# Compact 64-wide diagonal blocks, multiplied as 64x64 quarters, in two chunked recurrences

## The chip, the cores and the metric

The kernel runs on one core of a Trainium2 chip. The metric is the device time of one execution in microseconds (us). TensorE (PE) does the matrix products, VectorE (DVE), ScalarE (ACT) and GpSimd (POOL) the elementwise work, SyncE (SP) and ACT issue the transfers. Each engine works off its own list of instructions in the order in which the program wrote them, and semaphores tie the lists together.

## The reference, cut to what matters

The model is one block with two recurrent mixers side by side, cross attention and an MLP, and then a second block with two kinds of attention. 256 tokens, width 2048, all in f32. The change touches the two mixers only:

```python
# gated delta rule, 8 heads of width 128, chunks of 64 in the reference
M = where(strict, (kb @ kc.T) * gamma, 0)            # strictly lower triangular
sol = triangular_solve(M + eye, [vb, kb * exp(G)])   # unit lower triangular
v_new = U_c - W_c @ S
o = qd @ S + Aqk @ v_new
S = S * exp(gl) + kt.T @ v_new

# RWKV-7, 16 heads of width 64, token by token
S = S * w_t + (S @ a_t) b_t.T + v_t k_t.T
o_t = S @ r_t
```

## The kernel before

**Weights.** All large products stream their weights: SP loads 1 MB pieces, ACT rounds each half of one to a head (line 631), DVE takes the rest (line 638), and PE multiplies head by head, head by rest and rest by head (line 666 with 256 moving columns, line 669 with 512). One step of such a block is a *piece* of six matmuls. Four pieces use up one half, and a ring of four halves lies between the splits and PE.

**The mixers' stage.** While the pieces of the first projection (and of the cross attention's K and V) pass, two long dependent chains run beside them. `tensor_gdn` and its namesakes on the other engines do the delta rule for one head after the other, in PSUM banks 2 to 4. `tensor_rwkv` does RWKV for one pair of heads after the other, in banks 5 to 7. Both work on 128-token tiles. A pair of RWKV heads gives four systems (two heads, two tiles); each is a 128x128 matrix with two 64x64 blocks on its diagonal and zeros beside them. They stand in `gr` (grams), 128x128 each.

**Inverting by levels.** Both chains invert a unit triangular matrix by doubling. POOL or DVE masks the matrix to one level (`lv`, lines 1289, 1294, 1670, 1674), PE multiplies it with the inverse so far (step y: line 1109 for the delta rule, 1367 for RWKV), ACT copies that out of PSUM (1190, 1487), PE multiplies with the inverse from both sides (step z: 1115 and 1116; in RWKV two steps, z on line 1375 and zt on line 1382), and DVE adds the result to the inverse and its transpose (1248; 1601 and 1604). The delta rule does levels 1 to 6 on 128x128 matrices, RWKV levels 1 to 5, both with full 128x128 matmuls. Around this stand the grams (1355, 1356, masked on 1589), a turn (1360 and 1102), and in RWKV the products nv, xa, uv and within (1387, 1391, 1396, 1415, 1416).

**What sets the order.** A string per engine, `ORDER["mixers"]`, read by `walk`: b is one piece, r the next step of RWKV, g the next step of the delta rule, a number repeats. PE does exactly this sequence, and waits where a step's input isn't there. After the last piece of the V block the operand is replaced by the mixers' output, and the output projection begins.

An f32 matmul leaves two records in the trace, each with its own weight load; a transpose leaves one. In a shape such as `128*64 128x128` the first part is the weights (rows*columns), the second the moving operand.

Of the kernel before, what the change touches and what calls it, by code (L numbers as in the profile page):

```python
# [15 lines left out]
P = 128  # L16
# [14 lines left out]
RW_H, RW_D, RW_C = 16, 64, 64  # L31
RW_W = RW_H * RW_D
# [15 lines left out]
def _columns():  # L48
    at, out = 0, {}
    for name, n in (("ident", P), ("blockones", P), ("le", P), ("gt", P), ("gdn_mask", 2 * P),  # L50
                    ("level", 7 * P), ("rw_mask", 4 * P), ("headsel", 2), ("reset", T), ("na_mask", 64)):
        out[name] = (at, n)
        at += n
    return out, at
# [12 lines left out]
def constants():  # L67
# [3 lines left out]
    def put(name, a):  # L71
# [8 lines left out]
    put("level", np.stack([((i >> l + 1) == (j >> l + 1)) & ((i >> l) % 2 == 1) & ((j >> l) % 2 == 0)  # L80
                           for l in range(7)], 1) * 1.0)
    same = i // RW_C == j // RW_C
    put("rw_mask", np.stack([same & (j < i), same & (j <= i)] * 2, 1) * 1.0)
# [82 lines left out]
def pieces(b):  # L166
# [15 lines left out]
            "26bg17bg13b3r75br6br3br2brb4r4br2br2b2r2br3b3r2b2r2br2b2rbr2br3b2rbrbr2brbr3brbr3brb2r20b2r5b2r9br27"  # L182
            "br3br4b2r2b3r4br5bgbr2gb3r2b2g2rbgr2bgrgrgrgbgrgrgrbgrgrg2rgrbgrbgrbgrbrbgb2grbgrgr9bg19b3gb2rb2r12b"
            "g5bgbg13bg2bgrbg2bg2bg2bgbg3bgrbg4bgbg5bgbrg2bgbrg2r2g2rgbg3brbgr2br3g2r2b3rbgbg3r2bg2brgrgrgrgbgrg2"
            "rgrbgrbgrbgrbrbgrbgrgrbg2bgb2gbgb2rbgb2r7bgbr2b3g3br2br2bgbg2bg2rb3rg2bgbgrbgrbg3rgb3rg2rgrg2rgrgrgb"
            "2rgrgbrgbr2gbrgbrgbr2br3b2rg4b3g2b2rb2rbg2bgbg4bg3bgbg2bgbg2bgbg2bg2bg2bg2bg2bg2bgbgbg2b2g2bgbrg4br2"
            "brg3b2rg3r2g3br2br2gb3rgb3rgb3rgb3rgrgb2rgrgbrgrbgrbgrbgr2brg2rgbgbg2bgbg2r2g2rg6br5br3bgbr4b2rg3r2g"
            "3br2br2gb3rgb3rgb3rgb3rgrgb2rgrgbrgrbgrbgrbgr2brg2rgbgbg4b2rg2r2gbgbg5br6brbg3br2b3g2rbrb2rg3bgbrbgr"
            "2b3rg2b3rgb3rg3rgbrg2rbrgbrgrbgrbgrbgbgrbgrb2rg2bgbgb2gb2rgbgb2r8brbg5br2br2b2rb3r3brbrb3rb3rb3rb3rb"
            "rb2r2brbrbrbrbrbrbrb2r6br33b"  # L190
        ),
        "scalar": (
            "sk6sksk2g3srsgsr2sksk7sksk7sksks3rsrs4r2s3rsrsrkyskyrsyr3ysr2yr2s3r3srkrsk2ysysysys2ysys3rsrksk2ysys"
            "2ysysysys4rskysk2y2r2yrs2ygsygrsgrgrgs4gr2grgsgrgrg2rgs3gsgrgkrsk2ysys2ysysysygs2gsrk2rskysy3gysy2gs"
            "2ysysysgrgskg3rskygyrsygysygys2ysgsgrg2r3gs2rgs2grk3ygryskgy2g2ygyrs2grgrg2rgs2grsgr2gs2gs3rsrgs2gks"
            "k4rgs4g3rs2grsg2rgrgrgrg3rgs4g2srgrs2gks3k5g2s2gsgsgsgsgsgkgs2kg2k3rg3krg4k3rgrsg3r2gsrgr2gs2g2rgrgr"
            "gs3r2gsgrgrs4gsrk3rs3kgs4r2sg3r2gsrgr2gs2g2rgrgrgs3r2gsgkrgrs3kgs3g3rsrgs4r2s3g2rsr3gsgrkrs3krgrg2rg"
            "s3r2gs2gsrgrgs3gs3rsrsks3k2rs2rs2r2srs2rs2rsrks3k2rsr3srsr2sks3k7sks3k7sks3k"
        ),
        "vector": (  # L200
            "4sk4sgrsr2srgsrgrg20srsrs6rs5rs5rs7r2syryrsyrsyryryrysy2rsrs2rs2rs2rs4rysyrysyry2syrysy2rs3rsrsysyry"
            "syrysysysy3rs5rs5rsryrsryry4rsy2sr2gr2gs2r3g2r2gs2rgr2g2rg2rsrgrs2g3rgrysygysygysysysygrs2rs2r2g3rsy"
            "sygysygsysygysygsgrs5rgsrygsyrygrsyrygsyrysyg3rsg4rs2rg3r2gr2gs2grsr2grygrygrsyry3grsrgr2g2rg2rsrgrg"
            "4rs2rgrsr2g3rgrsgrsgrg6rs3r2g2rsgrg2rs2r3g5rsrgsg4rg2rg2rgrgrsrg2r2grgsrgsrgrg4rs2rgrg2rgs2gs2gsgsgs"
            "gsgsgsgsr2krg2k2rgkrkrg2r2k4rg3rg2rg2rgs6r2gs2grsr3g6rgrsgrg2rg2rsrg4rg2rsrg5rsr2g2rs3rg4rsrg2rsrg2r"
            "g2rs6r2gs2grsr3g6rgrsgrg2rg2rsrg4rg2rs3rsrg3r2gs2rg4rs3rgrsrg2rgrs4r2grgs2rg2rs3grs5rg3rsgrg2rgsrg2r"
            "srg5rgrsrgrg3rsrgsg3rg2rs5rs3rs4rs2rs4r2s3rs4rs2r2s2rs2rs2rs4rs2rsrs3r17s"
        ),
        "gpsimd": (
            "13rgrgrgrgr5gr4gr4g3rgrgrg2r6grgr2g2rgr2g2rgrgr2gr8grg3r2g2rg2r5g2rg3r2g2rg2r5g2rg2r2grg3rgr4grg9r"  # L210
# [125 lines left out]

def half_tile(x):
    return x.rearrange("p a t -> p (a t)")


class Program:
# [97 lines left out]
    def gdn_tiles(self, take):  # L439
# [7 lines left out]
        self.ma = take("m_a_T", NT, 2, P)  # L447
        self.xq, self.yy = take("inverse", 2, NT, P), take("level_product", NT, P)
        self.g_st, self.rr, self.g_qs = take("state", P), take("rhs", P), take("q_state", P)

    def rw_tiles(self, room, take):
# [13 lines left out]
        self.gr = take("grams_T", 4, 4, P)  # L465
# [24 lines left out]
    def semaphores(self):  # L490
# [47 lines left out]
        self.g_act = marks("gdn_scalar", "le", "gamma", "sq", "tail", "k_T", "q_T", "kb_T", "x0", *levels(7, "yc"),  # L538
# [523 lines left out]
    def tensor_gdn(self, h):  # L1062
# [38 lines left out]
        for i in range(NT):  # L1101
            m = pe.transpose(b0[:, i * P:(i + 1) * P], self.xq[:, 1, i, :], ident)
        inc(m, "x0")
        for l in range(1, 7):
# [8 lines left out]
            for i in range(NT):  # L1113
                if l < 6:
                    pe.matmul(b2[:, i * P:(i + 1) * P], self.xq[:, 1, i, :], self.yy[:, i, :], start=True, stop=True)  # L1115
# [1229 lines left out]
```

## Time and profile before

| what | value |
|---|---|
| median of 3 runs | 2629.84 us (2628.52 to 2636.08) |
| the profiled execution | 2623.84 us |
| its span, first to last instruction | 2622.2 us |
| PE busy | 2480.1 us, 95% of the span |
| DVE, ACT, POOL busy | 1429.3, 1088.7, 208.7 us |
| mixers' stage with its pieces | about 30 to 934 us |

A row of the timeline gives the start, the time until the end of the last of the merged records, the engine, line and operation, output and inputs, shapes and the number of records. Since a matmul's record holds its way through the array, two records overlap; the pace is read from start to start. A group's row gives busy time, the mean of one, and idle time before it with its releaser.

### The profile page before, as it was taken

How to read it: one execution, taken by the hardware profiler on the slowest of the kernel's cores; microseconds unless marked ns; L12 is line 12 of the kernel's file. 1: busy time of each engine (PE TensorE's matmuls, PEld its weight loads, DVE VectorE, ACT ScalarE, POOL GpSimd, SP SyncE). 2: the span in 40 equal slices, each digit the busy share in tenths (PEclk: the TensorE clock that was granted, in tenths of full speed). 3: DMA queues.
4: the chain of work that ended last, by engine and by line, in shares of the span. 5: the costliest groups of instructions: out<-in, count | busy, mean ns of one | idle time of the engine just before them, and what ended most of it. 6: DMA issues, size and time to landing. Idle time of an engine off the chain costs nothing.

```text
span 2622.2 us, 38786 instructions
## 1 busy us (share of the span) xinstructions
PE 2480.1 (95%) x16714; PEld 2241.9 (85%) x16714; DVE 1429.3 (55%) x1956; ACT 1088.7 (42%) x1602; POOL 208.7 (8%) x208
## 2 busy tenths in 40 slices
PE   6999999989999988988899999999999899999995
PEld 6999999988898777986798898897897798889874
DVE  4478686665666444334544444444444445556566
ACT  5434343343343334333444344344443444445442
POOL 0010212322221000000000010000010000000001
PEclk9999999999999999999999999999999999999998
DMA  6535353352334574333455565565565455566643
GB/s 232 174 115 179 106 169 98 90 160 74 98 114 136 167 266 161 126 116 126 148 161 188 182 179 191 177 185 185 179 190 177 153 175 179 174 188 177 177 151 122
DMA packets 233319, 415.86 MB, mean 159 GB/s; under 512 B 28409, under 2 KB 49404, under 8 KB 231740
## 3 DMA queue, kind: packets, MB, share of 16 engines
q1 hardware_dynamic: 213708, 385.75, 46.6%
q10 hardware_dynamic: 19440, 27.64, 3.0%
q8 instruction: 131, 2.15, 0.3%
q14 instruction: 40, 0.33, 0.0%
HBM read 402.77 MB, written 18.44 MB: 161 GB/s over the span
## 4 chain that ended last, share of the span: by engine, by line
PE 86%; DVE 7%; ACT 3%; issue 2%; DMA 1%; ACTq 0%; SPq 0%; POOL 0%; DVEq 0%; POOLq 0%
PE bank L666 42%; PE bank L669 27%; ACT weights_head L631 2%; DVE weights_rest L638 2%; PE bank L757 1%; PE bank L1367 1%; PE bank L1382 1%; PE bank L1375 1%; PE bank L1109 1%; PE bank L1116 1%; PE bank L1115 1%; DVE h L714 1%; PE bank L1705 1%; PE bank L1799 1%; PE bank L1792 1%
## 5 line engine op out<-in xcount | busy, mean ns | idle before, releaser
L638 DVE TENSOR_TENSOR weights_rest<-weights_raw,weights_head 128x1024 fp32r<-128x1024 f32 (+1 forms) x696 | 851.8, 1225 | 921.6 <-ACT weights_head L631 920.6
L631 ACT ACTIVATE weights_head<-weights_raw 128x1024 fp32r<-128x1024 f32 (+1 forms) x696 | 734.2, 1056 | 1074.0 <-PE bank L666 571.8
L666 PE MATMUL bank<-operand_head,weights_head 128*128 128x256 f32 x3248 | 948.5, 292 | 16.8 <-issue 7.2
L666 PE MATMUL bank<-operand_rest,weights_head 128*128 128x256 f32 x3248 | 920.6, 283 | 0.0
L666 PE MATMUL bank<-operand_head,weights_rest 128*128 128x256 f32 x3248 | 920.5, 283 | 0.0
L666 PEld LDWEIGHTS bank<-operand_head,weights_head 128*128 128x128 f32 x3248 | 624.2, 192 | 38.1 <-issue 22.8
L666 PEld LDWEIGHTS bank<-operand_rest,weights_head 128*128 128x128 f32 x3248 | 624.7, 192 | 0.7
L666 PEld LDWEIGHTS bank<-operand_head,weights_rest 128*128 128x128 f32 x3248 | 623.7, 192 | 0.0
L669 PE MATMUL bank<-weights_head,operand_head 128*128 128x512 f32 x640 | 258.6, 404 | 26.4 <-issue 11.5
L669 PE MATMUL bank<-weights_rest,operand_head 128*128 128x512 f32 x640 | 253.4, 396 | 0.0
L669 PE MATMUL bank<-weights_head,operand_rest 128*128 128x512 f32 x640 | 252.9, 395 | 0.0
L669 PE MATMUL bank<-weights_head,mlp_hidden_head 128*128 128x512 f32 x512 | 203.2, 397 | 4.3 <-DVE h L714 4.3
L669 PE MATMUL bank<-weights_rest,mlp_hidden_head 128*128 128x512 f32 x512 | 202.3, 395 | 0.0
L669 PE MATMUL bank<-weights_head,mlp_hidden_rest 128*128 128x512 f32 x512 | 202.3, 395 | 0.0
L669 PEld LDWEIGHTS bank<-weights_head,operand_head 128*128 128x128 f32 x640 | 122.5, 191 | 61.8 <-issue 21.8
L669 PEld LDWEIGHTS bank<-weights_head,operand_rest 128*128 128x128 f32 x640 | 122.5, 191 | 26.6
L669 PEld LDWEIGHTS bank<-weights_rest,operand_head 128*128 128x128 f32 x640 | 122.7, 192 | 24.0
L669 PEld LDWEIGHTS bank<-weights_head,mlp_hidden_head 128*128 128x128 f32 x512 | 96.0, 188 | 31.9 <-DVE weights_rest L638 9.2
L669 PEld LDWEIGHTS bank<-weights_head,mlp_hidden_rest 128*128 128x128 f32 x512 | 96.0, 188 | 23.3
L669 PEld LDWEIGHTS bank<-weights_rest,mlp_hidden_head 128*128 128x128 f32 x512 | 96.1, 188 | 22.7
L2308 POOL TENSOR_TENSOR mlp_relu<-mlp_relu 128x512 f32<-128x512 f32 x32 | 35.3, 1102 | 625.2 <-ACT mlp_relu L706 625.2
L1248 DVE TENSOR_TENSOR gdn_inverse<-gdn_inverse,bank 128x512 f32<-128x512 f32 (+1 forms) x48 | 30.8, 641 | 45.2 <-PE bank L1116 45.0
(356 smaller groups left out, 2216.8 us busy)
## 6 DMA issues: line engine op xcount, KB each, us to landing
weights_raw<-in_w_in_dram SPq DMA_DIRECT2D x120, 1024.0 KB, 5.4
weights_raw<-in_mlp_w_up_dram SPq DMA_DIRECT2D x64, 1024.0 KB, 5.5
weights_raw<-in_mlp_w_down_dram SPq DMA_DIRECT2D x64, 1024.0 KB, 5.0
weights_raw<-in_w_out_dram SPq DMA_DIRECT2D x32, 1024.0 KB, 5.1
weights_raw<-in_xattn_wk_dram SPq DMA_DIRECT2D x16, 1024.0 KB, 6.1
weights_raw<-in_xattn_wv_dram SPq DMA_DIRECT2D x16, 1024.0 KB, 5.5
weights_raw<-in_xattn_wq_dram SPq DMA_DIRECT2D x16, 1024.0 KB, 5.1
weights_raw<-in_xattn_wo_dram SPq DMA_DIRECT2D x16, 1024.0 KB, 5.0
```

The costliest lines, as they stand in the source:

```text
L631: self.act.activation(head, raw, ACT.Copy).then_inc(self.head_made, 1)
L638: self.dve.tensor_tensor(rest, raw, head.bitcast(F32), ALU.subtract).then_inc(self.rest_made, 1)
L666: m = pe.matmul(bank[:, o:o + T], w[:, k, c * P:(c + 1) * P], x[:, kt, :], **kw)
L669: m = pe.matmul(bank[:, :], x[:, kt, g * P:(g + 1) * P], w[:, k, :], **kw)
L714: i = self.dve.tensor_tensor(part, part, self.ps[g][:, :], ALU.add)
L757: m = self.pe.matmul(bank[:, c * T + t * P:c * T + (t + 1) * P], x[:, t, ct * P:(ct + 1) * P], by(t), start=True, stop=True)
L1109: m = pe.matmul(b1[:, i * P:(i + 1) * P], self.lv[:, l % 2, i, :], self.xq[:, 0, i, :], start=True, stop=True)
L1115: pe.matmul(b2[:, i * P:(i + 1) * P], self.xq[:, 1, i, :], self.yy[:, i, :], start=True, stop=True)
L1116: m = pe.matmul(b2[:, (2 + i) * P:(3 + i) * P], self.yy[:, i, :], self.xq[:, 1, i, :], start=True, stop=True)
L1248: inc(dve.tensor_tensor(x, x, b2[:, lo * 2 * P:4 * P], ALU.subtract), f"q{l}")
L1367: m = pe.matmul(bx[:, n * P:(n + 1) * P], self.lvr[:, l % 2, n, :], self.xr[:, n, :], start=True, stop=True)
L2308: pool.tensor_tensor(r, r, r, ALU.mult).then_inc(self.m_pool, 1)
```

## The change

Matrices with 64-wide diagonal blocks no longer keep their zeros. `gr`, the masks, the levels and the inverses are 64 columns wide: rows 0 to 63 hold the upper block, rows 64 to 127 the lower one. Each product of two such matrices is two matmuls, one on rows and columns 0 to 63 of the array and one on 64 to 127. RWKV's grams are computed one 64x64 block and one head at a time (16 matmuls with 128 moving columns for eight with 256), z and zt become one step with one add on DVE. The delta rule does levels 1 to 5 on the blocks; its level 6, which joins the two blocks of a tile, becomes two steps y6 and z6 of one quarter per tile, and the full matrix is put together in `qf` for the two solves. All elementwise steps shrink with the matrices. The four strings of the mixers are new; those of the attention and everything after the mixers' stage are as before. Line numbers of the changed kernel are marked where they are used.

```diff
@@ the constants
-                    ("level", 7 * P), ("rw_mask", 4 * P), ...
+                    ("level", 6 * C), ("rw_mask", 4 * C), ("ident_c", C), ...
@@ ORDER["mixers"]["tensor"], the last line of each
-            "rb2r2brbrbrbrbrbrbrb2r6br33b"
+            "rbrbrbrbrbrbrbrbrbrb2r2brbrbrbrbrbrbrb2r6brb"
@@ tensor_gdn
-        for l in range(1, 7):
+        for l in range(1, 6):
             yield f"y{l}"
...
             for i in range(NT):
-                m = pe.matmul(b1[:, i * P:(i + 1) * P], self.lv[:, l % 2, i, :], self.xq[:, 0, i, :], start=True, stop=True)
+                for r in (row_half(0), row_half(1)):
+                    m = pe.matmul(b1[r, i * C:(i + 1) * C], self.level[l % 2][r, i, :], self.xq[r, 0, i, :], start=True, stop=True)
...
+        yield "y6"
+        pe.wait_ge(*V.at("m_off", h))
+        pe.wait_ge(*V.at("q5", h))
+        for i in range(NT):
+            m = pe.matmul(b1[low, i * C:(i + 1) * C], self.m_off[up, i, :], self.xq[up, 0, i, :], start=True, stop=True)
+        yield "z6"
+        pe.wait_ge(*A.at("yc6", h))
+        for i in range(NT):
+            m = pe.matmul(b2[up, i * C:(i + 1) * C], self.yy[low, i, :], self.xq[low, 1, i, :], start=True, stop=True)
@@ tensor_rwkv
-        for n, a, i, c in both:
-            yield f"gr{n}"
-            pe.matmul(bank[:, 0:2 * P], self.b_T[c, i * P:(i + 1) * P], rhs, start=True, stop=True)
-            inc(pe.matmul(bank[:, 2 * P:4 * P], self.k_T[c, i * P:(i + 1) * P], rhs, start=True, stop=True), f"gr{n}")
+        for k in range(2 * NT * 2):
+            s, i, kind = k // 4, k // 2 % 2, k % 2
+            cols, x = slice(i * P + s * C, i * P + (s + 1) * C), (self.b_T, self.k_T)[kind]
+            for a, (c, bank) in enumerate(zip(halves, (by, bz))):
+                m = pe.matmul(bank[halves[s], (2 * i + kind) * P:(2 * i + kind + 1) * P], x[c, cols], ar[c, i, :, halves[s]],
+                              start=True, stop=True)
...
+            yield f"z{l}"
+            pe.wait_ge(*A.at(f"yc{l}", q))
             if l < 5:
-                yield f"z{l}"
                 for n in range(4):
-                    m = pe.matmul(by[:, n * P:(n + 1) * P], self.qr[:, n, :], self.yr[:, n, :], start=True, stop=True)
-                inc(m, f"z{l}")
-            yield f"zt{l}"
+                    for r in halves:
+                        pe.matmul(by[r, n * C:(n + 1) * C], self.qr[r, n, :], self.yr[r, n, :], start=True, stop=True)
             for n in range(4):
-                m = pe.matmul(bz[:, n * P:(n + 1) * P], self.yr[:, n, :], self.qr[:, n, :], start=True, stop=True)
-            inc(m, f"zt{l}")
+                for r in halves:
+                    m = pe.matmul(by[r, (4 + n) * C:(5 + n) * C], self.yr[r, n, :], self.qr[r, n, :], start=True, stop=True)
+            inc(m, f"z{l}")
@@ scalar_gdn
+        for r in (row_half(0), low):
+            a = act.activation(self.qf[r, :, r], self.xq[r, 1, :, :], ACT.Copy)
@@ vector_rwkv
-            if l < 5:
-                inc(dve.tensor_tensor(xr[:, :, :], xr[:, :, :], sys4(by), ALU.add), f"x{l}")
-            inc(dve.tensor_tensor(qr[:, :, :], qr[:, :, :], sys4(bz), ALU.add), f"q{l}")
+            inc(dve.tensor_tensor(self.xqr[:, lo:2 * T], self.xqr[:, lo:2 * T], by[:, lo:2 * T], ALU.add), f"q{l}")
```

PE's list where both chains are in their levels, at the middle of the stage; 1375 and 1382 are RWKV's z and zt, 1367 its y, 1109 the delta rule's y, 1115 and 1116 its z. Before, the steps follow each other with no piece in between:

```order
L1375 MATMUL bank<-rw_rkv_tanh_or_inverse 128x128 x4
L1382 MATMUL bank<-rw_rkv_tanh_or_inverse 128x128 x4
L1109 MATMUL bank<-gdn_inverse,gdn_gamma_or_m_level 128x128 x2
L1367 MATMUL bank<-rw_rkv_tanh_or_inverse,rw_decays_or_m_level 128x128 x4
L1115 MATMUL bank<-gdn_level_product,gdn_inverse 128x128
L1116 MATMUL bank<-gdn_inverse,gdn_level_product 128x128
```

The same place now; 1128 and 1130 are the delta rule's z, 1426 and 1429 RWKV's z, 1122 the delta rule's y, 676 a piece:

```order
L1130 MATMUL bank<-gdn_inverse,gdn_level_product 64x64 x2
L676 MATMUL bank<-operand_head,weights_head_57 128x256
L676 MATMUL bank<-operand_rest,weights_head_57 128x256
L676 MATMUL bank<-operand_head,weights_rest_55 128x256
...
L1426 MATMUL bank<-rw_rkv_tanh_or_inverse 64x64 x8
L1429 MATMUL bank<-rw_rkv_tanh_or_inverse 64x64 x8
L1122 MATMUL bank<-gdn_inverse,gdn_gamma_or_m_level 64x64 x4
```

A piece of full-width matmuls now stands between two groups of quarters. The last pair of RWKV, before; a row of z, zt and y between two pieces (669):

```order
L669 MATMUL bank<-weights_head_58,operand_rest 128x512
L1375 MATMUL bank<-rw_rkv_tanh_or_inverse 128x128 x4
L1382 MATMUL bank<-rw_rkv_tanh_or_inverse 128x128 x4
L1367 MATMUL bank<-rw_rkv_tanh_or_inverse,rw_decays_or_m_level 128x128 x4
L669 MATMUL bank<-weights_head_59,operand_head 128x512
```

And now, with y on line 1419 and the pieces on line 679:

```order
L679 MATMUL bank<-weights_head_60,operand_rest 128x512
L1419 MATMUL bank<-rw_rkv_tanh_or_inverse,rw_decays_or_m_level 64x64 x8
L679 MATMUL bank<-weights_head_57,operand_head 128x512
L679 MATMUL bank<-weights_rest_55,operand_head 128x512
L679 MATMUL bank<-weights_head_57,operand_rest 128x512
...
L1426 MATMUL bank<-rw_rkv_tanh_or_inverse 64x64 x8
L1429 MATMUL bank<-rw_rkv_tanh_or_inverse 64x64 x8
```

Each step of the last pair now has a piece of its own behind it, and one piece is left after the last step where 33 were left before.

## Rows read from the trace of the kernel before

**Rows 1.** The page's first part: busy us (share of the span) xinstructions.
```profile
PE 2480.1 (95%) x16714; PEld 2241.9 (85%) x16714; DVE 1429.3 (55%) x1956; ACT 1088.7 (42%) x1602; POOL 208.7 (8%) x208
```

**Rows 2.** Busy time by stretch; columns as in the first line.
```profile
core 0: us, PE busy (x) PEld busy (x) DVE busy (x) ACT busy (x) POOL busy (x), PEclk, DMA share, GB/s
30.00:905.00 875.00, 856.73 (x6583) 796.80 (x6584) 566.53 (x1004) 363.58 (x690) 160.98 (x154) 1.00 0.41 132
```

**Rows 3.** PE's waits, 30 to 905 us: us in total, times, longest.
```profile
PE bank L1360 <- DVE rw_rkv_tanh_or_inverse L1596: 4.0, 6, 1.3
PE bank L813 <- DVE operand_rest L838: 3.9, 4, 2.4
...
PE bank L669 <- ACT rw_kv_out L706: 0.3, 1, 0.3
```

**Rows 4.** PE's groups by line, 30 to 905 us: xrecords | busy, mean ns.
```profile
L1367 PE MATMUL bank<-rw_rkv_tanh_or_inverse,rw_decays_or_m_level 128*128 128x128 f32 x320 | 44.0, 281 | 1.3 <-DVE rw_rkv_tanh_or_inverse L1601 1.1
L1355 PE MATMUL bank<-rw_a_r_T,rw_b_T 64*128 64x256 f32 x64 | 17.3, 413 | 0.0
L1391 PE MATMUL bank<-rw_rkv_tanh_or_inverse,rw_k_a_natural 128*64 128x128 f32 x64 | 5.3, 285 | 0.0
L1360 PE MATMUL bank<-constants,rw_rkv_tanh_or_inverse 128*128 128x128 f32 x32 | 5.2, 285 | 4.0 <-DVE rw_rkv_tanh_or_inverse L1596 4.0
```

**Rows 5.** Timeline of PE, one level of the last pair: start, us, line, shapes, xrecords.
```profile
837.29 0.48 PE L669 MATMUL bank<-weights_head,operand_head 128*128 128x512 f32 x1
...
838.75 1.05 PE L1375 MATMUL bank<-rw_rkv_tanh_or_inverse 128*128 128x128 f32 x8
839.63 1.06 PE L1382 MATMUL bank<-rw_rkv_tanh_or_inverse 128*128 128x128 f32 x8
840.74 1.13 PE L1367 MATMUL bank<-rw_rkv_tanh_or_inverse,rw_decays_or_m_level 128*128 128x128 f32 x8
841.62 0.48 PE L669 MATMUL bank<-weights_head,operand_head 128*128 128x512 f32 x1
```

**Rows 6.** Timeline of PE, the grams of the last pair, which use half the rows.
```profile
825.28 0.70 PE L1355 MATMUL bank<-rw_a_r_T,rw_b_T 64*128 64x256 f32 x2
825.82 0.59 PE L1356 MATMUL bank<-rw_a_r_T,rw_kd_T 64*128 64x256 f32 x2
826.34 0.50 PE L669 MATMUL bank<-weights_head,operand_head 128*128 128x512 f32 x1
...
827.93 0.71 PE L1355 MATMUL bank<-rw_a_r_T,rw_b_T 64*128 64x256 f32 x4
828.47 0.61 PE L1356 MATMUL bank<-rw_a_r_T,rw_kd_T 64*128 64x256 f32 x4
828.91 0.59 PE L1355 MATMUL bank<-rw_a_r_T,rw_b_T 64*128 64x256 f32 x2
829.34 0.59 PE L1356 MATMUL bank<-rw_a_r_T,rw_kd_T 64*128 64x256 f32 x2
```

**Rows 7.** Timeline of PE, half-column weights (1421) between full-width matmuls.
```profile
878.69 0.39 PE L1415 MATMUL bank<-rw_v_b_natural,rw_grams_T 128*128 128x64 f32 x2
878.91 0.39 PE L1416 MATMUL bank<-rw_k_unit_or_u,rw_grams_T 128*128 128x64 f32 x2
879.23 0.66 PE L1421 MATMUL bank<-rw_states,rw_a_r_T 128*64 128x128 f32 x8
879.81 0.50 PE L669 MATMUL bank<-weights_head,operand_head 128*128 128x512 f32 x1
880.15 0.39 PE L669 MATMUL bank<-weights_rest,operand_head 128*128 128x512 f32 x1
```

**Rows 8.** Timeline at 859.15 us, loads and matmuls of line 1391 only.
```profile
859.15 0.34 PE L1391 MATMUL bank<-rw_rkv_tanh_or_inverse,rw_k_a_natural 128*64 128x128 f32 x2
...
859.15 0.20 PEld L1391 LDWEIGHTS bank<-rw_rkv_tanh_or_inverse,rw_k_a_natural 128*64 128x64 f32 x4
```

**Rows 9.** Groups of DVE, ACT and POOL in the levels, 30 to 905 us.
```profile
L638 DVE TENSOR_TENSOR weights_rest<-weights_raw,weights_head 128x1024 fp32r<-128x1024 f32 x168 | 208.0, 1239 | 111.2 <-ACT weights_head L631 110.8
L1604 DVE TENSOR_TENSOR rw_rkv_tanh_or_inverse<-rw_rkv_tanh_or_inverse,bank 128x512 f32<-128x512 f32 x40 | 27.3, 684 | 11.1 <-PE bank L1382 10.7
L1487 ACT ACTIVATE rw_rkv_tanh_or_inverse<-bank 128x512 f32<-128x512 f32 x40 | 23.8, 596 | 75.1 <-PE bank L1367 74.0 <-DVE silu_out L884 1.1
L1190 ACT ACTIVATE gdn_level_product<-bank 128x256 f32<-128x256 f32 x48 | 18.3, 381 | 54.7 <-PE bank L1109 54.5
L1601 DVE TENSOR_TENSOR rw_rkv_tanh_or_inverse<-rw_rkv_tanh_or_inverse,bank 128x512 f32<-128x512 f32 x32 | 21.9, 685 | 38.8 <-PE bank L1375 38.8
```

**Rows 10.** RWKV's last turn, and the end of the stage on PE.
```profile
L1427 PE MATMUL bank<-constants,lora x16: 270/272/330, 210.2 to 888.2; 128*128 128x128 f32 x16
...
934.14 0.39 PE L669 MATMUL bank<-weights_head,operand_rest 128*128 128x512 f32 x1
938.98 0.77 PE L669 MATMUL bank<-weights_head,operand_head 128*128 128x512 f32 x1 [4.45 <-issue]
```

More of the change, by code:

```diff
@@ L79, in constants @@
     put("gdn_mask", np.stack([j < i, j <= i], 1) * 1.0)
[L80 to L83, printed above, removed]
+    r, t = np.arange(P)[:, None] % C, np.arange(C)[None, :]
+    put("level", np.stack([((t >> l + 1) == (r >> l + 1)) & ((t >> l) % 2 == 1) & ((r >> l) % 2 == 0)
+                           for l in range(6)], 1) * 1.0)
+    put("rw_mask", np.stack([r < t, r <= t] * 2, 1) * 1.0)
+    put("ident_c", (r == t) * 1.0)
     put("headsel", (j // RW_D == np.arange(2)[None, :]) * 1.0)
@@ L334, in two, with row_half @@
     return bank[:, 0:n * P].rearrange("p (a c) -> p a c", a=n)
+def row_half(s):
+    return slice(C * s, C * (s + 1))
 def half_tile(x):
@@ L1150, in scalar_gdn @@
         b0, b1, b2 = self.ps[2:5]
-        hs, ss = self.hs, self.g_ss
+        hs, ss, low = self.hs, self.g_ss, row_half(1)
+        blocks = lambda bank: bank[:, 0:NT * C].rearrange("p (i c) -> p i c", i=NT)
         if h == 0:
@@ L1386, in tensor_rwkv @@
         for n, a, i, c in both:
-            m = pe.matmul(bx[:, n * RW_D:(n + 1) * RW_D], gr[:, n, 2, :], self.vb_n[:, i, c], start=True, stop=True)
+            for r in halves:
+                m = pe.matmul(bx[r, n * C:(n + 1) * C], gr[r, n, 2, :], self.vb_n[r, i, c], start=True, stop=True)
         inc(m, "nv")
@@ L1390, in tensor_rwkv @@
         for n, a, i, c in both:
-            m = pe.matmul(by[c, i * P:(i + 1) * P], self.ka_n[:, 2 + i, c], self.qr[:, n, :], start=True, stop=True)
+            for r, bank in zip(halves, (by, bz)):
+                m = pe.matmul(bank[c, i * C:(i + 1) * C], self.ka_n[r, 2 + i, c], self.qr[r, n, :], start=True, stop=True)
         inc(m, "xa")
@@ L1395, in tensor_rwkv @@
         for n in range(4):
-            m = pe.matmul(bz[:, n * RW_D:(n + 1) * RW_D], self.qr[:, n, :], self.nv[:, n, :], start=True, stop=True)
+            for r in halves:
+                m = pe.matmul(bx[r, n * C:(n + 1) * C], self.qr[r, n, :], self.nv[r, n, :], start=True, stop=True)
         inc(m, "uv")
@@ L1495, in scalar_rwkv @@
             act.wait_ge(*self.gate_pe.at("turned"))
-        inc(act.activation(self.xa_T[:, :], by[:, 0:T], ACT.Copy), "xac")
+        by_row = self.xa_T[:, :].rearrange("p (i s c) -> p s i c", i=NT, s=2)
+        for s, bank in enumerate((by, bz)):
+            a = act.activation(by_row[:, s, :, :], bank[:, 0:P].rearrange("p (i c) -> p i c", i=NT), ACT.Copy)
+        inc(a, "xac")
         yield "uc"
         act.wait_ge(*E.at("uv", q))
-        inc(act.activation(self.ur[:, :, :], quarter(bz), ACT.Copy), "uc")
+        inc(act.activation(self.ur[:, :, :], quarter(bx), ACT.Copy), "uc")
         yield "oc"
```

232 lines of the change are left out of this document (129 added, 103 removed).

## The prediction

> **What bounds the kernel now.** I read the page's busy times first: PE works in 95% of the span, DVE in 55%, ACT in 42% [rows 1]. The change touches the mixers' stage alone, so I cut that out, 30 to 905 us: PE is busy for 856.7 of 875 us at the full granted clock, DVE for 566.5, ACT for 363.6, and the DMA engines have a share of 0.41 [rows 2]. Then PE's waits in this stretch: 13 rows, 4.0 us the longest and 0.3 the shortest, sum 18.7 us [rows 3]. So the stage is bound by how long PE takes for its list, and not by the two dependent chains, which the pieces cover. A saving on PE is worth its full length; one on DVE, ACT or POOL is worth nothing by itself. The profiled execution took 2623.84 us, 6.0 below the median 2629.84; I make the sum against the former and add the 6.0 at the end.
>
> **What PE's list costs, before.** A full-width f32 group of four matmuls leaves eight records; z starts at 838.75 and zt at 839.63 [rows 5], so 0.88 us for eight, 0.11 each. The 576 changed f32 matmuls of RWKV's y, z, zt, nv, uv and within (320 records for y's 160 [rows 4]) are 1152 records, its 32 transposes 32 [rows 4]; the delta rule's y and z are 272 matmuls, 544 records, its transposes 16. Together 1744 x 0.11 = 191.8 us. A moving side of 64 columns isn't cheaper there: line 1415's two records at 878.69 are followed by line 1416's at 878.91 [rows 7], again 0.11 each, as for 128. RWKV's grams: two records of 256 columns take 0.43 to 0.44 us (828.91 to 829.34 [rows 6]), 0.215 each. 64 matmuls, so 128 records, 27.5 us if in single file. But eight of them pass in 0.98 us where two heads' grams, on different rows of the array, stand side by side (827.93 to 828.91 [rows 6]), so a pair saves 0.86; PE's list has six such pairs, which leaves 22.3. xa (line 1391, 64 records [rows 4]) uses half the columns, two at a time: 64 x 0.108 / 2 = 3.5. Sum 217.6 us.
>
> **What it costs now: the quarters.** 1280 quarter matmuls in RWKV (x0 64, y 320, z 576, nv, xa and uv 64 each, within 128) and 544 in the delta rule (x0 32, y 160, z 320, y6 and z6 16 each) are 3648 records. No 64x64 matmul is in the trace, so I bound one. Time in the array goes with the moving columns (0.215 for 256, and line 1421's eight records of 128, two at a time, start 0.055 apart: 0.66 us less the 0.27 of the last, over seven gaps [rows 7]), so 64 columns are 0.054. The load of 64 columns goes as fast: four loads span 0.20 us, of which the last takes 0.14 [rows 8], two groups of two, about 0.055 apart. In single file a record would cost 0.054, two at a time 0.027. Which of them? On different rows [rows 6] and on different columns matmuls do overlap: two records of line 1391 stand within one row of 0.34 us, where one lasts about 0.32 [rows 8]. The two quarters of a pair differ in both. I take 0.031, near the low end, since the nearest rows both show overlap, and a little above it because no row shows 32 short records on end: 3648 x 0.031 = 113 us, with 1.7 more for y6 and z6, which use one quarter alone. The grams become 256 records of 128 columns, two heads at a time: 256 x 0.108 / 2 = 13.8. Sum 128.5.
>
> **What it costs now: the switches.** This is the term that the diff doesn't show. Going from full-width to half-width matmuls and back empties the array and loads weights with nothing behind them. Line 1416's second record starts at 879.02, full width would go on at 879.13; line 1421's eight records need 0.43, the first matmul of 669 another 0.23, which makes 879.79; the second one starts at 880.15 [rows 7]. One visit costs 0.35 us. I counted PE's list: 116 stretches that aren't full width before, 256 now, since almost every step of both chains has become one, with a piece behind it. 140 x 0.35 = 49 us. Inside the stretches 30 more changes from one kind of tiling to another, at less than half a visit, 5 us. Sum 54. A delta-rule step y alone loses by it: eight records of quarters, 0.25, and a visit, 0.35, against four full records, 0.44; RWKV's joined z gains, 1.0 and 0.35 against 1.76.
>
> PE's list: 128.5 + 54 - 217.6 = **-35 us**.
>
> **Work on the other engines.** Two adds per level on DVE (0.684 and 0.685) become one of the same width, the copy of y on ACT (0.596) half as wide (0.381 is the row of that width), the delta rule's likewise [rows 9]. RWKV's DVE work falls by some 5 us per pair; the delta rule gains two small copies per head on ACT (qf) and three masking steps on DVE, each under 0.7. All of it lies beside PE and I cost it at nothing. The cover for this is the pieces. At the stage's end it was thick: RWKV's last turn starts at 888.2, the last V matmul at 934.14 [rows 10], 46 us of 33 pieces; now one piece of 1.4 us follows it. The turn still needs three DVE steps after it, some 1.3 us, and the first two splits of the output projection's operand stand before the wait for them, so I cost the end at nothing too. What was spare there has been spent as cover between the steps: a piece behind each.
>
> **Waits.** I leave the 18.7 us as they are. In the last pair zt's records end at 840.69 and y starts at 840.74 [rows 5]; z's own add, 0.685 [rows 9], lay beside zt. Now z and zt end together, and the 0.68 of the one add plus two handovers fall into one piece of 0.72 (six at 0.12) and its switch. That is about even.
>
> So 2623.84 - 35 = 2589 for the profiled execution, and **2595** for the median.
>
> **Rivals.**
> *Quarters in single file.* If the two quarters of a pair don't overlap, a record costs 0.054: 197 us for 113, so 35 less becomes 47 more, 2677. It decides from 0.041 a record on (150 us over 3648). For it: rows 6 show the overlap with each head in a bank of its own, and in rows 8 both halves share rows; nothing shows two row groups writing one bank at once, which nearly all quarters now do. Against it: they write different partitions, as the column halves of line 1391 do.
> The Trainium skill, page "TensorEngine Tiling (Array Packing)", section "Gotcha 1: PSUM Pressure", states that different row tiles cannot access one PSUM bank at the same time. By that rule this rival's time holds; the trace neither bears it out nor excludes it.
> The Trainium skill, page "TensorE: Matmul & The Clock Gate", section "Back-to-back issue gap", gives 62 ns per matmul where the sequencer decodes in microcode. By it 3648 records are an estimated 226 us, and the kernel would be slower by about 78. The trace speaks against it, with the 0.055 us from start to start of line 1421 [rows 7].
> *The chains become the bound.* With one piece between dependent steps, 72 handovers from z to y (8 pairs x 4, 8 heads x 5) are about even. 0.3 us lost at each is 22 us; and where a split of 1.24 us [rows 9] stands on DVE ahead of the add, say at one in five, another 15. PE's waits would go from 18.7 to some 50: 2615 to 2632. For it: the cover at the end is gone. Against: all engine steps got shorter.
> *Better than that.* Two quarters at the full 0.027 save another 15 us, and shorter steps may take up to 8 of the waits: 2572 to 2580.
>
> **How the numbers follow.** Forecast, 2582 to 2612: 58%. Better: 10%. The chains: 17%, half of it within 0.3% or 7.9 us of the present time, about what a measurement of this kernel can tell from no change, and half faster. Quarters near single file: 11%, of which 2 near no change. The rest, 4%, is that the new lists collide somewhere I did not cost, split between same and slower. Faster 0.77, same 0.12, slower 0.11. For 8 in 10 the range goes from 2572 to 2640: the low end takes in 0.027 a record, the high end the chains and a record of 0.043.
>
> **What would show it.** After: 64x64 records in pairs that start within 0.02 us and eight pairs in about 0.5 us confirm the quarter term; 16 records in 0.9 refute it. A full-width matmul that starts some 0.15 after the last quarter and a second one 0.33 later confirm the switch. PE's waits in the stage near 19 us confirm the cover; waits on DVE's add ahead of y, or on ACT's copy ahead of z, make it the chains. After the stage nothing may differ.

## The result, and the profile after

The changed kernel takes **2541.89 us** (median of 4 runs, 2540.06 to 2550.75) against 2629.52 (2628.52 to 2636.08): a ratio of 0.967, 95% interval 0.965 to 0.969, 87.6 us faster. The prediction said 2595, 35 us faster, with a range from 2572. So the sign was right and the size was not: 53 us are missing from its sum. The profiled execution took 2542.27 us, its span is 2541.0. Six of the 53 are no part of the kernel: the prediction made its sum from the profiled execution of before (2623.84), arrived at 2589 and added the 6.0 us between that execution and the median; after, profile and median lie 0.4 apart. Profile against profile, 2542 stands against 2589: 47 are missing.

The page's first part, as in [rows 1]:

```profile
PE 2414.0 (95%) x18682; PEld 2155.6 (85%) x18682; DVE 1367.8 (54%) x1933; ACT 1076.8 (42%) x1626; POOL 163.9 (6%) x200
```

The whole difference lies in the mixers' stage. Before, V's last matmul starts at 934.14 [rows 10]; now (timeline of PE after) it starts at 852.87, 81.3 us earlier, and the idle 4.45 us behind it have not changed:

```profile
852.87 0.40 PE L679 MATMUL bank<-weights_head,operand_rest 128*128 128x512 f32 x1
857.72 0.47 PE L679 MATMUL bank<-weights_head,operand_head 128*128 128x512 f32 x1 [4.45 <-issue]
```

From there to the end of the span it is 1688 us in both. Busy time from 30 us to V's last matmul, first of before, then of after (columns as in [rows 2]):

```profile
30.00:934.14 904.14, 885.60 (x6709) 820.37 (x6710) 579.92 (x1015) 376.06 (x703) 160.98 (x154) 1.00 0.42 135
```

```profile
30.00:852.87 822.87, 818.99 (x8677) 732.86 (x8678) 515.46 (x988) 362.65 (x725) 116.13 (x146) 1.00 0.46 148
```

PE's busy time falls by 66.6 us, its idle time from 18.5 to 3.9, by 14.7. PE's waits in the stage, as in [rows 3], are now these; lines 1360, 1367, 1091 and 1086 have none left, and mem_quarter's line (813, now 823) has 0.7 of 3.9:

```profile
PE bank L676 <- DVE weights_rest L648: 2.7, 1, 2.7
PE bank L1128 <- ACT gdn_level_product L1219: 1.1, 1, 1.1
PE bank L1390 <- DVE rw_b_T L1637: 0.9, 1, 0.9
PE bank L823 <- DVE operand_rest L848: 0.7, 1, 0.7
```

One level of the last pair on PE, as in [rows 5]:

```profile
805.81 0.39 PE L679 MATMUL bank<-weights_head,operand_rest 128*128 128x512 f32 x1
806.12 0.68 PE L1426 MATMUL bank<-rw_rkv_tanh_or_inverse 64*64 64x64 f32 x16
806.64 0.63 PE L1429 MATMUL bank<-rw_rkv_tanh_or_inverse 64*64 64x64 f32 x16
807.20 0.50 PE L679 MATMUL bank<-weights_head,operand_head 128*128 128x512 f32 x1
807.54 0.39 PE L679 MATMUL bank<-weights_rest,operand_head 128*128 128x512 f32 x1
...
808.47 0.40 PE L679 MATMUL bank<-weights_head,operand_rest 128*128 128x512 f32 x1
808.80 0.68 PE L1419 MATMUL bank<-rw_rkv_tanh_or_inverse,rw_decays_or_m_level 64*64 64x64 f32 x16
809.41 0.50 PE L679 MATMUL bank<-weights_head,operand_head 128*128 128x512 f32 x1
```

z with its 32 records takes 1.39 us from the last piece record to the next (805.81 to 807.20), y with 16 takes 0.94 (808.47 to 809.41): 16 records are 0.45 us, 0.028 each. That is about half of the 0.054 that the prediction had for single file, so two at a time. The second piece record stands 0.34 behind the first (807.20, 807.54), as forecast. The joined add of this level on DVE:

```profile
807.32 0.69 DVE L1657 TENSOR_TENSOR rw_rkv_tanh_or_inverse<-rw_rkv_tanh_or_inverse,bank 128x512 f32<-128x512 f32 x1 [0.80 <-PE bank L1429]
```

It ends at 808.01, and y starts at 808.80: 0.79 us to spare.

### The profile page after: what moved, and what is told of

Same layout as the page of the kernel before. It is cut to its first block, busy times and chain, and to the rows that moved or that the text cites. A ratio compares the mean times of both kernels' runs of the same rounds, so it can differ in the third digit from the quotient of the medians.

```text
span 2541.0 us, 42707 instructions
## 1 busy us (share of the span) xinstructions
PE 2414.0 (95%) x18682; PEld 2155.6 (85%) x18682; DVE 1367.8 (54%) x1933; ACT 1076.8 (42%) x1626; POOL 163.9 (6%) x200
## 4 chain that ended last, share of the span: by engine, by line
PE 88%; DVE 5%; ACT 3%; issue 2%; ACTq 0%; SPq 0%; DMA 0%; POOL 0%; DVEq 0%; POOLq 0%
PE bank L676 46%; PE bank L679 28%; ACT weights_head L641 2%; DVE weights_rest L648 2%; PE bank L767 1%; PE bank L1419 1%; PE bank L1429 1%; PE bank L1426 1%; PE bank L1845 1%; DVE h L724 1%; PE bank L1758 1%; PE bank L1860 1%; PE bank L1852 1%; PE bank L1745 1%; PE bank L1128 1%
## 5 line engine op out<-in xcount | busy, mean ns | idle before, releaser
L676 PE MATMUL bank<-operand_head,weights_head 128*128 128x256 f32 x3248 | 952.1, 293 | 14.4 <-issue 5.4
L1657 DVE TENSOR_TENSOR rw_rkv_tanh_or_inverse<-rw_rkv_tanh_or_inverse,bank 128x512 f32<-128x512 f32 (+1 forms) x40 | 25.4, 634 | 39.4 <-PE bank L1429 39.4
```

The costliest lines, as they stand in the source:

```text
L676: m = pe.matmul(bank[:, o:o + T], w[:, k, c * P:(c + 1) * P], x[:, kt, :], **kw)
```

## The experiments

"Stage" is the time from 30 us to V's last matmul, with PE's busy and idle time in it, read from one profiled execution as in the two rows above. Ratios, with 95% intervals, are against the kernel before as it was timed beside each group of runs: 2629.52 for after, 2626.79 for e1 to e4, 2629.49 for e5 to e8, 2629.44 for e9 to e12. So medians of different groups can be off against each other by some 3 us.

| kernel | median us | ratio | stage | busy | idle |
|---|---|---|---|---|---|
| before | 2629.52 | | 904.1 | 885.6 | 18.5 |
| after | 2541.89 | 0.967 (0.965 to 0.969) | 822.9 | 819.0 | 3.9 |
| e1_quarters_old_order | 2595.45 | 0.988 (0.986 to 0.991) | 877.4 | 825.6 | 51.9 |
| e2_full_new_order | 2627.58 | 1.000 (0.999 to 1.001) | 901.0 | 889.4 | 11.6 |
| e3_single_file | 2583.44 | 0.984 (0.982 to 0.985) | 864.4 | 860.2 | 4.2 |
| e4_slower_add | 2545.21 | 0.969 (0.968 to 0.971) | 826.6 | 821.0 | 5.7 |
| e5_before_levels_apart | 2623.99 | 0.997 (0.996 to 0.999) | 898.4 | 880.7 | 17.7 |
| e6_after_levels_apart | 2543.84 | 0.968 (0.966 to 0.969) | 826.0 | 821.8 | 4.2 |
| e7_quarters_old_order_two_adds | 2559.82 | 0.974 (0.973 to 0.975) | 843.1 | 819.0 | 24.1 |
| e8_rwkv_quarters_only | 2557.21 | 0.973 (0.971 to 0.974) | 839.7 | 831.2 | 8.4 |
| e9_more_visits | 2575.88 | 0.980 (0.979 to 0.982) | 854.3 | 850.1 | 4.2 |
| e10_quarters_twice | 2623.79 | 0.998 (0.997 to 0.999) | 903.0 | 899.1 | 3.8 |
| e11_full_twice | 2769.05 | 1.054 (1.052 to 1.056) | 1050.1 | 1037.1 | 13.0 |
| e12_x0_on_vector | 2533.76 | 0.964 (0.962 to 0.966) | 814.0 | 809.5 | 4.4 |

### Arithmetic or order: e1 and e2

The change has two halves, new arithmetic and a new order. Each was run with the other's old half. e1 takes the changed kernel with the order strings of before; PE's z step is split where zt stood:

```
                     pe.matmul(by[r, n * C:(n + 1) * C], self.qr[r, n, :], self.yr[r, n, :], ...)
+            yield f"zt{l}"
```

> The changed kernel's arithmetic (quarters, joined add, level 6 apart) under the order of before: PE issues z's first half where z stood and the second where zt stood, and the joined add stands where zt's add stood. Counted on PE's list, 174 visits to matmuls that are not full width, against 95 before and 235 after. Theory 1, the list: PE's own time falls by 100 us for the records (221 full-width and gram us become 120, at the 0.029 us per quarter record that the trace of after shows) and rises by 79 x 0.34 = 27 for the visits, so -73 against before. What remains is the stalls. If the shorter steps alone took the stalls of before away (some 28 us), this kernel runs at 2525 to 2535, faster than the changed one. If it is the new order that took them away, they stay or grow, because in the old order dependent steps of the chains stand next to each other with no piece between: 2555 if they stay at some 30 us, 2580 to 2600 if each shortened step is less cover for the next.

Measured: 2595.45. That is the worse end of what was expected of the order. PE's waits in its stage (us in total, times, longest):

```profile
PE bank L1419 <- DVE rw_rkv_tanh_or_inverse L1662: 33.8, 29, 2.4
PE bank L1402 <- ACT rw_v_b_natural L1526: 5.1, 7, 0.9
PE bank L822 <- DVE operand_rest L847: 3.9, 4, 2.4
```

Two thirds of its 51.9 us of idle time is y waiting for the joined add: 1.2 us each time, since in the old order nothing stands between zt and y. Such a wait also costs more than its length. Busy time around one of them (one stretch a row; the third figure from the end is the granted clock):

```profile
825.00:827.00 2.00, 0.05 (x2) 0.08 (x3) 1.81 (x2) 0.00 (x0) 0.00 (x0) 1.00 0.00 0
827.00:828.00 1.00, 1.00 (x17) 0.88 (x17) 0.00 (x0) 0.03 (x1) 0.00 (x0) 0.58 0.00 0
828.00:830.00 2.00, 2.00 (x5) 1.61 (x6) 0.00 (x0) 0.35 (x1) 0.00 (x0) 0.50 0.03 8
```

After nearly 2 us without a matmul the clock is granted at half, 1.2 GHz, for some 3 us, and PE's busy time there buys half the work. e1 has seven such spells in its stage, 24 us in all, worth up to 12 us of work. In the stages of before and after the granted clock is 1.00 throughout.

e2 is the other half: full-width matmuls and two adds, in the new order, with z and zt in one step of PE and the four grams in two banks:

```
-            yield f"gr{n}"
-            bank, rhs = (by, bz, bx, by)[n], half_tile(ar[c, i, :, :])
+            if n == 0:
+                yield "gr"
+            bank, rhs = (by, bz, by, bz)[n], half_tile(ar[c, i, :, :])
```

> The arithmetic of before (full-width matmuls, two adds per level) under the changed kernel's order: z and zt in one step of PE, the four grams in one step and in two banks, the two adds in one step of DVE. 87 visits that are not full width, against 95. The grams' two banks cost a stall of about 1 us in each of 8 pairs. If the new order by itself took the stalls away (28 us), it runs 20 to 25 us faster than before: 2605 to 2612. If the stalls went because the steps became shorter, they stay or grow with the second add in the chain (32 levels x 0.68 us): 2635 to 2660.

Measured: 2627.58, no difference from before; neither expectation. Idle time does fall by 6.9 us, but waits for the grams' banks are 3.1 of what is left:

```profile
PE bank L1359 <- DVE rw_grams_T L1594: 3.1, 3, 1.1
```

And twice, each time behind a wait of 1.0 to 1.2 us for such a bank, PE runs at half clock for some 7 us, which costs up to 7 us of work together. In this stretch the mean is 0.66, with 0.50 from 863 to 868; before's is 1.00 over the whole stage:

```profile
860.00:870.00 10.00, 8.85 (x25) 6.34 (x24) 6.15 (x7) 0.27 (x1) 1.78 (x1) 0.66 0.13 50
```

So the old arithmetic, as measured with these bank waits and this clock, gains nothing from the new order; the new arithmetic with its joined add gains 31 us without it (2626.79 in that comparison to 2595.45) and 88 with it.

### The joined add: e7 and e4

e7 is e1 with the add taken apart again. z's half has its own bank and its own add, and y waits for that alone:

```
+                inc(m0, f"x{l}")
                 yield f"zt{l}"
...
-            pe.wait_ge(*(A.at("x0", q) if l == 1 else V.at(f"q{l - 1}", q)))
+            pe.wait_ge(*(A.at("x0", q) if l == 1 else V.at(f"x{l - 1}", q)))
```

> Quarters under the old order as in the run above, but with the add taken apart again in RWKV: z's half is added right behind z, in its own bank, while PE does zt's half, and y waits for that add alone. In that run PE waited 33.8 us in 29 waits for the joined add. If the joined add under an order without a piece between zt and y is the reason, most of these waits go: some 0.2 to 0.4 us stay at each of 32, since zt's half now lasts about 0.5 us, so 2568 to 2578. If it is the shorter steps by themselves that cover too little, whichever add y waits for, it stays above 2585.

Measured: 2559.82, better than either expectation. The wait ahead of y falls from 33.8 us to 2.7:

```profile
PE bank L1419 <- DVE rw_rkv_tanh_or_inverse L1663: 2.7, 5, 0.8
```

The joined add was the reason. So the quarters alone, with two adds and the old order, are worth 70 us of the 88; the new order and the joined add together bring the other 18. Quarters with two adds in the new order were not run, so what the joined add costs or saves there is not shown. How much longer the add could be under the new order is told by e4, which puts one more DVE operation ahead of each add:

```
+            inc(dve.tensor_scalar(self.xqr[:, lo:2 * T], self.xqr[:, lo:2 * T], 1.0, None, ALU.mult), f"d{l}")
+            mine(f"d{l}")
```

> The changed kernel, with one more DVE operation in each level of both chains: a multiplication by one of the same operands, ahead of the joined add, which waits for it. 40 in RWKV and 40 in the delta rule, 0.4 to 0.7 us each with the handover, all of it between z's end on PE and the next y. If the piece between dependent steps is cover to spare, less than 8 us slower: up to 2550. If the handovers are about even, as the prediction had it, nearly all is lost on PE: 30 to 50 us slower, 2570 to 2590.

Measured: 2545.21, 3.3 us over the changed kernel (6 by the two ratios). The operations are there, 28.7 us of them (DVE's groups of e4; x times, busy, mean ns):

```profile
L1659 DVE TENSOR_SCALAR rw_rkv_tanh_or_inverse<-rw_rkv_tanh_or_inverse 128x512 f32<-128x512 f32 (+1 forms) x40 | 16.2, 405 | 34.7 <-PE bank L1431 34.7
L1288 DVE TENSOR_SCALAR gdn_inverse<-gdn_inverse 128x256 f32<-128x256 f32 x40 | 12.5, 313 | 20.3 <-PE bank L1130 20.3
```

PE's stage grows by 3.8, and y now shows a wait at 8 of the 32 levels of RWKV in which it needs the joined add:

```profile
PE bank L1421 <- DVE rw_rkv_tanh_or_inverse L1661: 1.7, 8, 0.3
```

What stands between dependent steps is cover to spare, though not everywhere. In e4's trace y starts within 0.15 us of the add's end at 14 of the 32 levels, which is as soon as it ever does, so there it waited for the add. In the trace of after y never starts sooner than 0.28 us behind it, and at half of the levels 0.78 or later.

### The prices of PE's list: e9, e10, e11

e9 puts a pair of identity quarters behind each of 70 early pieces:

```
+            if 58 <= self.pieces_done < 128:
+                for r in (row_half(0), row_half(1)):
+                    pe.matmul(self.ps[4][r, 0:C], self.c("ident")[r, r], self.c("ident")[r, r], ...)
```

> The changed kernel with 70 more visits: behind 70 pieces early in the stage, where PE runs pieces back to back, stands one pair of 64x64 quarters of the identity (four records) into a bank that nobody reads. Two steps of the list are priced by it. If a visit costs the 0.34 us that single steps of the trace show beyond their records, this is 70 x (0.34 + 4 x 0.029) = 32 us slower than the changed kernel, 2572 to 2576. If a visit is in truth cheaper, since part of it hides behind loads of weights, and this is why the list shrank by more than forecast: 0.2 a visit would give 2563 or less.

Measured: 2575.88, and PE's busy time is 31.1 us longer, 0.444 a visit. Less four records of 0.029 it is **0.33 us**. On the timeline (start, us) the quarters stand 0.21 behind the last piece record and the second piece record 0.23 behind the first, where 0.12 is the pace:

```profile
121.22 0.28 PE L676 MATMUL bank<-operand_head,weights_rest 128*128 128x256 f32 x1
121.43 0.33 PE L683 MATMUL bank<-constants 64*64 64x64 f32 x4
121.69 0.39 PE L676 MATMUL bank<-operand_head,weights_head 128*128 128x256 f32 x1
121.92 0.28 PE L676 MATMUL bank<-operand_rest,weights_head 128*128 128x256 f32 x1
122.03 0.28 PE L676 MATMUL bank<-operand_head,weights_rest 128*128 128x256 f32 x1
```

e10 issues each quarter of y and z twice (`for i in (0, 0, 1, 1)` for `range(NT)`, the same for the four heads' systems):

> The changed kernel with each quarter of y and z issued twice, pair by pair, into the same place: 1376 matmuls, 2752 records more, and not one visit more. At 0.029 us a record 80 us slower than the changed kernel, 2620 to 2624. At the prediction's 0.031 it would be 2627. If PE's time for the quarters lay partly in waits that other work sets, part of it would be hidden: below 2610.

Measured: 2623.79, 81.9 us over the changed kernel; PE's busy time grows by 80.1, **0.0291 us a record**, and idle stays at 3.8. e11 does the same to the full-width matmuls of before:

> The kernel before with each full-width matmul of y, z and zt issued twice: 720 matmuls, 1440 records more. At 0.1115 us a record, the pace inside a step, 160 us slower than before, 2785 to 2790; the waits between zt and y stay. If a full-width record costs more in the place where it stood (0.12, which would explain 15 us of the gain that the list leaves open), 2800.

Measured: 2769.05, 139.5 us over before, less than both expectations. The stage grows by 146.0, where 1440 records at 0.1115 are 160.6. So 14.6 us that PE spent waiting before are filled by the added work. Idle time shows 5.5 of them (18.5 to 13.0). The other 9 lay inside what the rows call busy. Both come from one profiled execution each, so they are good to a few us.

### Waits that look busy: e5 and e6

Here the matmuls of the levels read the identity, and PE waits for nobody within the levels:

```
-            pe.wait_ge(*A.at(f"yc{l}", h))
-                    pe.matmul(b2[r, i * C:(i + 1) * C], self.xq[r, 1, i, :], self.yy[r, i, :], ...)
+                    pe.matmul(b2[r, i * C:(i + 1) * C], ident[r, r], ident[r, r], ...)
```

> The kernel before, with the matmuls of y, z and zt of both mixers reading the identity instead of the chain's tiles, so that PE waits for no other engine within the levels (it still waits at their start and behind the last one); ACT, DVE and POOL do as many operations as before, on constants. What the levels compute is left out. The theory that splits the 88 us into a shorter list (about 51) and stalls that went (some 28, half of them hidden under the ends of records) expects the part of the stalls that lies in the levels to vanish: 8 to 15 us faster than before, 2612 to 2619. If the whole gain were list, and the levels' waits only the 1 to 2 us that PE's rows of waits give to lines 1367 and 1109, the time stays within 3 us of before.

> The same for the changed kernel: quarters of the levels, and the two steps of level 6, read the identity; what the levels compute is left out. Both theories expect that little was waited for here: 0 to 4 us faster than the changed kernel, 2538 to 2542. The difference between this run and the one before it is then the list's own part of the gain together with the stalls outside the levels: 70 to 78 us by the first theory, 85 by the second.

Measured: 2623.99, 5.5 us faster than before, less than the first theory's 8 to 15; and 2543.84, 2 us above the changed kernel, where both theories had it below. Neither median can be taken at its face. Seven of e5's ten executions lie at 2623 to 2624 with a mean granted clock of 0.980, three at 2612 to 2615 with 0.983 or 0.984, and the profiled one (2614.77) is of the three. And in both profiles PE begins the stage at half clock, ahead of any level, which before and after do not (columns as in [rows 2]; e5, e6, then after):

```profile
32.00:35.00 3.00, 2.80 (x13) 2.80 (x14) 2.75 (x4) 1.30 (x2) 0.00 (x0) 0.50 0.94 399
```

```profile
31.00:37.00 6.00, 5.68 (x26) 5.69 (x27) 3.37 (x5) 2.80 (x4) 0.00 (x0) 0.50 0.74 309
```

```profile
31.00:37.00 6.00, 6.00 (x53) 6.00 (x52) 2.79 (x4) 2.82 (x3) 0.00 (x0) 1.00 0.73 280
```

The piece record that starts at 49.64 before comes at 51.10 in e5, 1.5 us later, and the one at 48.02 after comes at 51.63 in e6, 3.6 later. From there to V's last matmul e5 is 7.2 us shorter than before, in spite of a second such spell at 574 us, and so close to the first theory's 8, and e6 0.5 shorter than after, as both theories had it. Of the 5.8 us that e5's whole stage is shorter only 0.8 was idle time; 4.9 was busy. Where, the timeline of e5 shows, one level of the last pair:

```profile
846.10 1.05 PE L1381 MATMUL bank<-constants 128*128 128x128 f32 x8
846.99 1.06 PE L1385 MATMUL bank<-constants 128*128 128x128 f32 x8
847.88 1.06 PE L1376 MATMUL bank<-constants 128*128 128x128 f32 x8
```

From zt's start to y's start it is 0.89 us. Before, it was 1.11 (839.63 to 840.74 [rows 5]): y was 0.22 late at this level. The page counts nothing idle, because a record is drawn with its run through the array, about 0.27 us, while the next could have started after 0.11.

### The rest: e3, e8, e12

e3 issues x0, y, z, nv and uv with all upper row halves ahead of all lower ones:

```
-                for r in halves:
-                    m = pe.matmul(bx[r, n * C:(n + 1) * C], self.lvr[l % 2][r, n, :], ...)
+            for r in halves:
+                for n in range(4):
+                    m = pe.matmul(bx[r, n * C:(n + 1) * C], self.lvr[l % 2][r, n, :], ...)
```

> The changed kernel, with the quarters of x0, y, z, nv and uv of both mixers issued with all upper row halves first and then all lower ones, so that neighbours share rows and columns and cannot run side by side; 1600 quarter matmuls, 3200 records. Grams, xa and within stay interleaved. If the overlap of the two quarters is what makes a record cost 0.029, it becomes 0.054 (64 columns at the pace of rows 6 and 7) or more: 80 us slower than the changed kernel, 2620 or above, so no faster than before. If the pace were set by issue and not by the array, the order of the quarters would not matter: 2540 to 2545.

Measured: 2583.44. The overlap is real and worth 41.5 us, but only half of what was expected: 0.013 a record on top of 0.029. Its timeline shows why, z (line 1425) and zt (1428):

```profile
839.32 0.79 PE L1425 MATMUL bank<-rw_rkv_tanh_or_inverse 64*64 64x64 f32 x13
839.89 0.27 PE L1428 MATMUL bank<-rw_rkv_tanh_or_inverse 64*64 64x64 f32 x1
839.94 0.22 PE L1425 MATMUL bank<-rw_rkv_tanh_or_inverse 64*64 64x64 f32 x1
840.00 0.22 PE L1428 MATMUL bank<-rw_rkv_tanh_or_inverse 64*64 64x64 f32 x1
```

The first record of zt, on the upper rows, starts before the last records of z on the lower rows: where the half changes, the end of one row of quarters runs beside the start of the next. Within one half the records of this z start 0.058 us apart, which is single file.

e8 leaves the delta rule at full width, with level 6 as it was:

> The changed kernel with the delta rule as it was before (full width, level 6 a level like the others); RWKV's quarters and the changed order stay. By records and visits the delta rule's part is small: 560 full-width records at 0.1115 are 62 us, its quarters 36, and 183 visits stand against 235, 18 us: 9 us slower than the changed kernel, with a few us of waits 2551 to 2558. If its shorter chain were what freed PE of stalls, half of the gain would be its own: 2575 or more.

Measured: 2557.21, 15.3 us over the changed kernel, 12.2 in PE's busy time and 4.5 idle. So the delta rule's part is small, as the prices say (9), and RWKV's is most of the gain.

e12 follows from all this: a visit costs 0.33 us and PE bounds the stage, while DVE is busy for 515 of 823 us. At level 0 only blocks of 2 by 2 are filled, so the turn x0 can be done in blocks of 32x32 on DVE:

```
-                m = pe.matmul(bx[r, n * C:(n + 1) * C], self.qr[r, n, :], ident[r, r], start=True, stop=True)
-        inc(act.activation(self.xr[:, :, :], quarter(bx), ACT.Copy), "x0")
+        inc(dve.transpose(self.xqr[:, 0:T], self.xqr[:, T:2 * T]), "x0")
```

> The changed kernel with the turns x0 of both mixers taken off PE: at level 0 only blocks of 2 by 2 are filled, so a transpose of 32x32 blocks on DVE gives the same, and PE's step and ACT's copy behind it fall away. PE saves per pair 16 records and a visit, 0.80 us, per head 8 records and a visit, 0.57: 11 us over 8 and 8 where the step stood alone between pieces, some 9 with those that share a visit. DVE gains 16 operations of some 0.3 to 0.6 us. If PE's list is what bounds the stage and the cover is to spare, 8 to 11 us faster than the changed kernel, 2531 to 2534. If the longer row of DVE steps ahead of level 1 is not covered: no gain, 2538 to 2545.

Measured: **2533.76**, the fastest of all, 8.1 us under the changed kernel's median; PE's busy time falls by 9.5 us, its idle time rises by 0.5. The two new groups on DVE:

```profile
L1643 DVE STREAM_TRANSPOSE rw_rkv_tanh_or_inverse<-rw_rkv_tanh_or_inverse 128x256 f32<-128x256 f32 x8 | 3.6, 446 | 0.3
L1275 DVE STREAM_TRANSPOSE gdn_inverse<-gdn_inverse 128x128 f32<-128x128 f32 x8 | 2.5, 312 | 0.3
```

## Why the prediction was wrong, by its own steps

**What bounds the stage** was right for the changed kernel. Work added to PE arrives at full length (e9, e10), work added to the chain on DVE hardly at all (e4). For the kernel before it was right only in the main: there 14.6 us of added work vanish in PE's waits (e11), so the chains did hold PE now and then.

**The list** was forecast at -35 and is about -50 by measured prices. This is a matter of size, and a third of the 47 that are missing. The terms: the quarters 106 us (3648 x 0.0291), not 113, and y6 and z6, single quarters 0.058 apart, 2 more. The grams: one pair's 32 records stand between piece records at 790.67 and 792.51; less the 0.49 that z and y above need there beside their records, 1.35 for each of 8 pairs, 11 and not 13.8. The switches: 140 x 0.33 = 46, not 49; the 5 for changes within a stretch no run prices. The full-width side, 217.6 at 0.110 a record, is 219 at the 0.111 of e5. Together -219 + 106 + 2 + 11 + 46 to 51 = -54 to -49. Each term was off a little, nearly all to the same side.

**"I leave the 18.7 us as they are"** is the step that failed. Idle time fell to 3.9: 14.7 us gone, none forecast, and 8 at most in the rival "better than that". Two readings were wrong. First, the handover from z to y was called about even, 0.68 us of add and two handovers against a piece of 0.72 and its switch. In the trace of after, from the end of z's last record to the start of the next y 1.01 us pass at the least and 1.52 in the middle of the 32 levels (807.27 to 808.80 in the level above, where the piece has 512 columns), and 28.7 us more of DVE's work in the handovers cost PE's stage 3.8 (e4). The cover was sized too small. Second, the new order was read as moving pieces, and its price was set at nothing. e1 and e7 show what it is for: with the joined add, the old order waits 33.8 us ahead of y.

**The row that was misread** is [rows 5]: "zt's records end at 840.69 and y starts at 840.74" was taken as no wait. Start to start, y was 0.22 late. e5 shows 4.9 us of such lateness in the levels, e11 some 9 us of busy time that added work filled. In the prediction none of it could be won, since it counted as work.

The lateness can be added up over the whole timeline of the stage. I count each record of a full-width step, and each piece record behind one, that starts more than 0.015 us later than its usual distance from the record ahead (0.111 behind 128 columns, 0.119 and 0.230 behind a piece's 256 and 512). Before, the sum is 31.6 us, of which 14.4 is drawn as idle and 17.2 as busy. After, it is 4.6, with another 2.5 at the steps in quarters; about 4 of the 7 are drawn as busy.

So 81.3 us of the stage are 49 to 54 of list, 14.7 of idle time (1.4 of it only because the first piece starts earlier in that execution, 30.28 against 31.72), and some 13 of waits drawn as busy, which leaves nothing beyond a few us. By e5 and e6, which wait for nothing in the levels, PE's busy time differs by 58.9 us, 5 to 10 more than the prices say; lateness drawn as busy, counted the same way, differs between the two by 7.

**The rivals.** Quarters in single file: refuted for this kernel (e10). Its price was not tested in full, since in e3 the two halves still overlap where they meet and 448 of the 3648 records stay as they were: 2583. All pairs at e3's 0.058 a record would be an estimated 104 us more than after, 2646, slower than before as the prediction had it with 2677. The Trainium skill, page "TensorEngine Tiling (Array Packing)", section "Gotcha 1: PSUM Pressure", would have it that row tiles cannot use one bank at the same time; here nearly all pairs do, into different partitions, and run at 0.0291 a record (e10). Nor do the 62 ns per matmul hold here that the Trainium skill, page "TensorE: Matmul & The Clock Gate", section "Back-to-back issue gap", gives without hardware decode, by the same number. The chains as the bound: not in this order, but in e1 it is what happened, at the very row that the prediction had named for it, DVE's add ahead of y.

**What would show it**: pairs, eight pairs in 0.45 us, the switch's 0.34 and the unchanged rest of the kernel were all seen. "PE's waits near 19 us" was the sign that failed.

## What to carry to other kernels

Read waits from start to start and not from the idle column: a short matmul that comes late within its predecessor's run through the array counts as busy. Where a change brings a new order along, price the order with it: joining two operations lengthens what the next step waits for, and needs something placed between: with the joined add the quarters were worth 31 us in the old order and 88 in the new one, with two adds 70 in the old. And once a step is cheap, its visit is the price: 0.33 us for each change of tiling and back is more than the four quarter matmuls (eight records, 0.23 us) of the delta rule's y, so steps are worth moving off the engine that bounds.

## What the runs showed of the hardware

- Two 64x64 f32 quarters on different rows and columns run side by side, though they write one PSUM bank: 0.0291 us a record. In e3, where neighbours share rows and columns, it is 0.042 on average, since records of the other row half start ahead of earlier ones of the list (e3's rows); within one half they start 0.058 apart.
- A change to 64x64 tiles and back costs 0.33 us (e9).
- After a wait of about 2 us PE ran at half clock, 1.2 GHz, for some 3 us (e1's rows), and in e2 for some 7 us behind a wait of 1.15 (0.50 from 863 to 868). Such a wait does not always bring it: before has one of 2.4 us in the stage [rows 3] at a granted clock of 1.00. The same 2.7 us wait ahead of the stage's first piece is followed by half clock in e5, e6 and e7 and by full clock in the other eleven profiles. What decides it, no run here tells.
- A DVE transpose of 128x256 f32 in 32x32 blocks takes 0.446 us, of 128x128 0.312 (e12).
